# Neighbourhood attention in a four-layer backbone: where the projections of the next head pair stand, and when its weights and tables are asked for

**Profiler page.** One profiled execution on the slowest core, in us unless ns is written; L12 is line 12 of the kernel. 1 busy time (PEld: TensorE's weight loads), 2 busy tenths in 40 slices (PEclk: granted clock), 3 DMA queues, 4 the chain that ended last, 5 costly groups with the idle time before them and its releaser, 6 DMA issues.

```text
span 2775.7 us, 61408 instructions; the slowest of 8 cores (2740.1 to 2775.7 us)
## 1 busy us (share of the span) xinstructions
PE 2098.1 (76%) x19536; PEld 1436.9 (52%) x19536; DVE 1645.4 (59%) x3620; ACT 1467.8 (53%) x3202; POOL 1026.5 (37%) x963
## 2 busy tenths in 40 slices
PE   6778888676877878875777787787768888787674
PEld 5456556433555555554344565665335555555531
DVE  2445556578455556565694455565784666565566
ACT  3446566534456556554444565665344556555532
POOL 1345556558010100011584366556580011111148
PEclk9888888888989989986898898888889999898777
DMA  9534453454788889888744443434537989888954
GB/s 295 130 90 92 96 113 73 95 153 150 153 149 151 145 151 160 153 133 119 171 160 121 109 93 97 99 87 96 159 144 156 157 139 147 135 141 136 134 140 158
DMA packets 631226, 373.11 MB, mean 134 GB/s; under 512 B 563136, under 2 KB 563456, under 8 KB 630912
## 3 DMA queue, kind: packets, MB, share of 16 engines
q1 hardware_dynamic: 606480, 326.96, 53.7%
q0 software_dynamic: 22848, 37.96, 9.2%
q10 hardware_dynamic: 1584, 4.29, 0.5%
HBM read 219.32 MB, written 36.70 MB: 92 GB/s over the span
## 4 chain that ended last, share of the span: by engine, by line
PE 33%; DVE 17%; DMA 17%; issue 14%; ACT 7%; POOL 6%; SPq 5%; DVEq 1%; ACTq 0%; POOLq 0%
DMA arena<-arena 12%; PE psum L667 6%; PE psum L659 6%; PE psum L571 4%; DVE t L1232 3%; PE psum L578 3%; PE psum L742 3%; DMA xt<-xt 2%; PE psum L727 2%; DVE xt L1272 2%; DVE bst L1275 2%; ACT arena L961 2%; DVE t L1237 2%; PE psum L769 2%; POOL xt L1353 2%
## 5 line engine op out<-in xcount | busy, mean ns | idle before, releaser
L961 ACT ACTIVATE arena<-t,nm 128x832 bf16<-128x832 f32 (+1 forms) x544 | 512.7, 943 | 407.8 <-DVE nm L1232 174.3
L1232 DVE CUSTOM_DVE_ANT_0 t<-psum,arena 128x832 f32<-128x832 f32 x416 | 391.9, 975 | 170.9 <-PE psum L727 161.0
L1495 POOL TENSOR_TENSOR arena<-arena 128x512 bf16<-128x512 f32 (+1 forms) x72 | 86.7, 1204 | 1034.4 <-DVE arena L1208 1025.8
L742 PE MATMUL psum<-arena 128*128 128x64 bf16 (+1 forms) x3520 | 230.4, 202 | 145.4 <-DMA arena<-arena 143.6
L578 PE MATMUL psum<-arena,hT 128*128 128x256 bf16 x2304 | 306.9, 296 | 24.5 <-DVE lnb L1095 21.0
L769 PE MATMUL psum<-arena,UT 128*128 128x512 bf16 x1120 | 268.6, 400 | 46.9 <-DMA UT<-arena 23.6
L667 PE MATMUL psum<-arena,hT 128*128 128x128 bf16 x4480 | 302.7, 231 | 0.0
L742 PEld LDWEIGHTS psum<-arena 128*128 128x128 bf16 (+1 forms) x3520 | 180.2, 102 | 231.3 <-issue 179.0
L659 PE MATMUL psum<-hT,arena 128*128 128x512 bf16 (+1 forms) x1216 | 290.3, 389 | 0.0
L667 PEld LDWEIGHTS psum<-arena,hT 128*128 128x128 bf16 x4480 | 278.1, 104 | 16.2 <-issue 7.0
L578 PEld LDWEIGHTS psum<-arena,hT 128*128 128x128 bf16 x2304 | 237.6, 105 | 79.5 <-issue 32.5
(11 more groups left out here) (133 smaller groups left out, 3664.7 us busy)
## 6 DMA issues: line engine op xcount, KB each, us to landing
adaW<-ada_w SPq DMA_DIRECT2D x81, 512.0 KB, 4.4
xs<-arena SPq DMA_DIRECT2D x54, 512.0 KB, 2.9
arena<-natab SPq DMA_DIRECT2D x32, 640.0 KB, 7.4
xt<-xs SPq DMA_DIRECT2D x35, 512.0 KB, 4.1
lnb<-rope SPq DMA_DIRECT2D x32, 512.0 KB, 4.9
xt<-xt SPq DMA_DIRECT2D x128, 128.0 KB, 3.9
arena<-na_w_in POOLq DMA_DIRECT2D x64, 256.0 KB, 6.2
arena<-arena SPq DMA_TRANSPOSE x624, 3.9
```

What stands on the lines that cost most here:

```text
L742: ins = e.matmul(ps[6][:, o:o + 64], lhsT=PT[0:m, 3 * hp + (n - 1) % 3, c * 128:(c + 1) * 128], rhs=V[p % 2][0:m, v, hp * 64:hp * 64 + 64] ...
L961: e.activation(out=E[:, 2 * hp + (n + 1) % 2, 0:cols], in_=Sx[:, hp, 0:cols], func=AF.Exp, scale=-1.0, bias=nm[:, (n + 1) % T, hp:hp + 1], ...
L1232: e.tensor_tensor_reduce(out=Sx[:, hp, c0:c0 + m], in0=S[hp][:, c0:c0 + m], in1=tab[:, 2 * (p % 2) + hp, tc:tc + m], scale=-1.0, scalar=3. ...
```

**Old kernel.**

- median of 3 runs: 2788.47 us (2770.37 to 2842.15)
- the profiled execution: 2777.22 us
- span of its slowest core (core 6): 2775.7 us
- spans of the 8 cores: 2740.1 to 2775.7 us
- TensorE busy: 2098.1 us, 76%
- VectorE busy: 1645.4 us, 59%
- ScalarE busy: 1467.8 us, 53%
- GpSimd busy: 1026.5 us, 37%
- packets of the queue that carries the transposes, share of 16 DMA engines: 53.7%
- granted clock of TensorE, mean over the span: 0.863 (1 is 2.4 GHz, 0.5 is 1.2 GHz)

**Computes.**

```python
q, k, v, g = jnp.split(h_lat @ w_in, 4, axis=-1)          # h is 1024 wide, each of the four too
...
s_loc = jnp.einsum('bhqd,bhqkd->bhqk', q_r, k_g) + bias   # 8 rows x 16 columns of keys around the query
s_ctx = jnp.einsum('bhqd,bhcd->bhqc', q_r, kc)            # and all 256 context tokens
p = softmax(concatenate([s_loc, s_ctx]))
o = p_loc @ v_g + p_ctx @ vc
y = (from_heads(o) * jax.nn.silu(g)) @ w_out
```

**Change tried.**

`na_slots` gives every tile of a pair a list of units that TensorE works on between the scores and the product with V. The gate units move from `extra` at tiles 0, 4, 8, 12 (and 16) into this list at tiles 2, 6, 10, 14, and the fifth one of layer 1 to the last tile. The 512-token k, q and v units fill the other tiles in order. The 256-token units go to the two ends: k0 and, in layer 1, q0 to tile 0, v0 to the last tile. In layer 1 each tile then has 512 tokens of projection; in layer 3 tile 0 (k0 and k1) and tile 15 (v4 and v0) have 768. TensorE waits at the start of a pair for the keys and queries only, and for the values before the first product with V.

GpSimd asks for the k, q and v weights of pair p+2 one before each of `product(l, p, 1)`, `product(l, p, 2)` and `product(l, p, 3)`, waiting for the units of pair p. The gate weights stay at the start of the pair. The five output chunks move from pair 6 to the start of pair 7. SyncE asks for one table ahead of tile 2 and for the other ahead of tile 7.

```diff
@@ -347,6 +347,23 @@
         qb = range(0 if need(l) else 1, len(blocks))
         return [("k", p, b) for b in range(len(blocks))] + [("q", p, b) for b in qb] + [("v", p, b) for b in range(len(blocks))]
+    def na_slots(l, p):
+        big = [(kind, p + 1, b) for kind in "kqv" for b in range(1, len(blocks))] if p + 1 < NP else []
+        slots = []
+        for i in range(len(na_tiles(l))):
+            if i % 4 == 2 and i < 16:
+                slots.append([("g", p, i // 4)])
+            else:
+                slots.append([big.pop(0)] if big and (i or not need(l)) else [])
+        if p + 1 < NP:
+            slots[0] = [("k", p + 1, 0)] + ([("q", p + 1, 0)] if need(l) else []) + slots[0]
+            slots[-1].append(("v", p + 1, 0))
+        if need(l):
+            slots[-1].append(("g", p, 4))
+        assert not big
+        return slots
     def na_ring(l):
         tiles, groups = na_tiles(l), na_groups(l)
@@ -357,20 +374,17 @@
             for i in range(T):
                 n = p * T + i
                 ex = extra.setdefault(n, [])
-                if i % 4 == 0:
-                    ex.append(("g", p, i // 4))
-                elif i % 4 >= 2 and ada:
+                if i % 4 >= 2 and ada:
                     ex.append(ada.pop(0))
-            if p + 1 < NP:
-                for i, u in enumerate(na_units(l, p + 1)):
-                    main[p * T + i] = u
+            for i, us in enumerate(na_slots(l, p)):
+                main[p * T + i] = us
             for g in range(NG):
                 end = p * T + min(4 * g + 4, T)
                 extra.setdefault(end + 1, []).append(("u", p, g))
         assert not ada
         order = []
         for n in range(NP * T + 3):
-            order += [main[n]] if n in main else []
+            order += main.get(n, [])
             order += [u for u in extra.get(n, []) if u[0] != "sc1"]
         bank = {u: RING[i % len(RING)] for i, u in enumerate(order)}
         before = {u: order[i - len(RING)] for i, u in enumerate(order) if i >= len(RING)}
@@ -720,19 +734,22 @@
                         pe.wait_ge(v_m, l, n, 1)
                     if n + 1 == p * T and p:
                         pe.wait_ge(v_k, l, p, len(blocks) - 1)
-                        pe.wait_ge(a_prj, l, *na_units(l, p)[-1])
+                        pe.wait_ge(a_prj, l, "q", p, len(blocks) - 1)
                     for j, (c0, key, m) in enumerate(na_tile(t)[0]):
                         for hp in range(2):
                             hs = slice(hp * 64, hp * 64 + 64)
                             ins = e.matmul(S[hp][:, c0:c0 + m], lhsT=UT[hs, p, tk(t)], rhs=KT[p % 2][hs, key:key + m], start=True, stop=True)
                             if j == len(na_tile(t)[0]) - 1:
                                 ins.then_inc(*p_s(l, n + 1, hp))
-                if n in main:
-                    na_unit_free(l, before.get(main[n]))
-                    na_unit(l, main[n], ps[bank[main[n]]])
+                for unit in main.get(n, []):
+                    na_unit_free(l, before.get(unit))
+                    na_unit(l, unit, ps[bank[unit]])
                 if 0 <= n - 1 < N:
                     p, i = (n - 1) // T, (n - 1) % T
                     chunks = na_tile(tiles[i])[2]
+                    if i == 0:
+                        pe.wait_ge(a_prj, l, "v", p, 0)
+                        pe.wait_ge(a_prj, l, "v", p, len(blocks) - 1)
                     if i % 4 == 0 and n - 1:
                         pe.wait_ge(v_o, l, *((p, i // 4 - 1) if i else (p - 1, len(groups) - 1)))
                     for hp in range(2):
@@ -960,8 +977,9 @@
                             act.wait_ge(d_pt[hp][(n - 1) % 3], l, n - 1)
                         e.activation(out=E[:, 2 * hp + (n + 1) % 2, 0:cols], in_=Sx[:, hp, 0:cols], func=AF.Exp, scale=-1.0,
                                      bias=nm[:, (n + 1) % T, hp:hp + 1], accum_out=den[:, (n + 1) % T, hp:hp + 1]).then_inc(*a_e(l, n + 1, hp))
-                    if hp == 0 and n in main:
-                        na_unit(l, main[n], ps[bank[main[n]]])
+                    if hp == 0:
+                        for unit in main.get(n, []):
+                            na_unit(l, unit, ps[bank[unit]])
                 for unit in extra.get(n, []):
                     na_unit(l, unit, ps[bank.get(unit, 7)])
@@ -1456,18 +1474,17 @@
             stored(l - 1)
             e.memset(E[:, :, 832:896], 0.0).then_inc(*g_pad(l))
             for p in range(NP):
-                if 1 <= p < NP - 1:
-                    pool.wait_ge(p_prj, l, "g", p - 1, G - 1)
-                    na_weights(l, 2, p + 1)
                 for g in range(G):
-                    if g == G - (T + 3) // 4 + 3:
-                        if p + 2 < NP:
-                            pool.wait_ge(p_prj, l, *na_units(l, p + 1)[-1])
-                            for i in (1, 0, 3):
-                                na_weights(l, i, p + 2)
-                        elif p + 2 == NP:
-                            pool.wait_ge(p_prj, l, *na_units(l, p + 1)[-1])
-                            wout_chunks(l, range(0, 5))
+                    if g == 0 and 1 <= p < NP - 1:
+                        pool.wait_ge(p_prj, l, "g", p - 1, G - 1)
+                        na_weights(l, 2, p + 1)
+                    if 1 <= g <= 3 and p + 2 < NP:
+                        kind = "_kqv"[g]
+                        pool.wait_ge(p_prj, l, kind, p, 0 if kind == "v" and p else len(blocks) - 1)
+                        na_weights(l, "qkgv".index(kind), p + 2)
+                    if p == NP - 1 and g == 0:
+                        pool.wait_ge(p_prj, l, "v", p, 0)
+                        wout_chunks(l, range(0, 5))
                     if p == NP - 1 and g == 1:
                         pool.wait_ge(p_s, l, p * T - 1, 1)
                         pool.wait_ge(p_pv, l, p * T - 1, 1)
@@ -1595,9 +1612,9 @@
             tables(l, 1)
             for p in range(NP):
                 for i in range(T):
-                    if i == 2 and 1 <= p < NP - 1:
+                    if i in (2, 7) and 1 <= p < NP - 1:
                         sp.wait_ge(v_m, l, p * T - 1, 1)
-                        tables(l, p + 1)
+                        tables(l, p + 1, [i // 7])
                     n = p * T + i
                     cols = 128 * len(na_tile(tiles[i])[2])
                     for hp in range(2):
@@ -1611,9 +1628,9 @@
                         if unit[0] == "row":
                             ada(unit[1] + 2)
-        def tables(l, p):
-
-            for hp in range(2):
+        def tables(l, p, heads=range(2)):
+            for hp in heads:
                 i = 2 * (p % 2) + hp
                 e.dma_start(out=tab[:, i, :], in_=natab[l // 2, 2 * p + hp]).then_inc(*d_tab[i](l, p, by=16))
```

**Outcome.** The kernel now needs 3.2% less time.

The changed kernel takes **2687.3 us**, median of 4 runs (2682.7 to 2688.8); the kernel before, 2779.4. The ratio is 0.968 [0.963, 0.973]: faster, by some 90 us. The forecast was 2607, 170 us less, in a range of 2555 to 2710. The direction was right; little more than half of the gain came. The time lies above the forecast's own range (2555 to 2660); the stated one holds it because it took in the rival that let loads keep their price (2689).

A forecast was written before the change was run, and what follows sets the result against it. No engine fills the stage; the order of waits between engines bounds it. Steps of 824 us plus loads of 49 make 873 against 1043.3, 170 less, so 2607 us from 2777.2; range 2555 to 2710.

The forecast's parts named there:

- the forecast's own range: Whole kernel: 2555 us if no load shows, to 2660 with dearer loads and longer layer-1 edge steps; chance 0.72.
- the rival that let loads keep their price: Attention loads: gates are levelled but the 130.6 us of transpose waits remain instead of 49; 2689 us, chance 0.13.
- The steps: Tile steps of 14 attention pairs, both layers, priced by chains of waits and summed without loads: 824 us.
- The gate step: Tiles 2, 6, 10, 14: scores, exponential, tanh, product, next scores take 3.54 us; four make 14.2 us a pair.
- Loads: Attention stages: six single loads a pair, four weights and two tables, cost 3.5 us a pair, 49 us for 14 pairs.
- the nearest row: Trace row used to price a single load: behind a 512 KB conditioning load the product with V lost 0.34 us.
- the rule on turns: DMA engines serve queues in turn, a packet at a time; spreading loads would bring nothing, the sum 82 us higher.
- The last pairs: Pair 7 of each layer: time left unchanged, as gates drain less but the five output chunks come in.
- The rival of draining gates: Gate steps: each gate still costs 5.75 us instead of 3.54, 124 us in all, or 2731 us; chance 0.08.
- The signs: Attention trace: pairs 0 and 7 some 465 and 408 us apart, transpose waits 30 to 70 us, clock above 0.87.

**Why the prediction was right, and where it failed.**

**The steps** held in sum. They were forecast at 824 us and took 809.8 without loads; layer-1 pairs with rows 61.0 on average (62.7), layer-3 pairs without rows 53.9 (54.9). The gate step shown is 3.51 us (3.54). Single tiles missed by more: the second step of a layer-3 pair takes 4.2 us without loads, where 3.2 had been put. The chain of waits read from the earlier trace rows was the right one.

**The step that failed is Loads**, and in it the price. The forecast took 3.5 us a pair, 49 in all; the runs show 128. The total missed by 80.7 us (2687.7 - 2607). Of that, loads are +79 and steps -14; the stretches of 14 pairs thus miss by 65. Four readings led there.

- *The wrong load as the nearest row.* The earlier trace rows shows a conditioning load; a lone one makes the slowest transpose 0.4 us later (4.8 - 4.4), so the row's 0.34 was no bad price for it. A lone weight load makes it 1.6 later (6.0 - 4.4). Four of the six loads of a pair are weights, and they alone cost 64 us. I had taken 256 KB as no dearer, but that is only what is written; the earlier trace rows had 6.2 us from issue to landing for it, against 4.4.
- *Loads that were not counted.* The 49 us are for six loads a pair. The 30 conditioning loads in these stretches, up to four to each pair with rows, are in no term. They are part of the 71 us that tables and conditioning loads cost; their own share was not measured.
- *Slack read before the change.* The earlier trace rows lost 0.34 us in the old order, whose drains gave transposes time to land. The same single loads make exponentials wait 72 us in the old order and 153 in the new. In both kernels the k, q and v weights leave at about tiles 5.5, 9.5 and 13.5; in the old order these are the long steps, with medians of 5.75 to 6.3 us, and without loads the new ones take 3.1 to 3.5. Waits beside a weight load alone are 2.5 us a core in the old order and 21 in the new. That the drains are what hid them follows from the order of time, not from a run that restored a drain alone. The rival named it ("shorter steps leave transposes less slack"), and the forecast gave it 0.13.
- *Six single loads.* There are five places: gate weights and the first table go out within about a microsecond of each other at tile 2, as GpSimd asks for the gate weights behind the product of the last group. Waits beside both are some 50 us, the largest class. Parting them moved most of these waits to other loads and gained at best 14 us.

By the rule on turns of the Trainium skill (DMA: Bandwidth & Descriptors, Queues, rings and completion order), as the prediction reads it, spreading would bring nothing and the time would be 82 us higher. The time came out so, but not for that reason: spreading brings some 36 us in the old order and 28 in the new (2715.2 - 2687.3). The rival's sum was right, its mechanism half so: the waits are those of other, shorter and more frequent delays. That its sum fits to 2 us is in part luck, as the steps came out 14 us lower and everything outside them 15 us higher.

**The last pairs** were left unchanged and are not: from its first exponential to that of its last tile, pair 7 is 7.4 us longer over both layers (68.6 and 62.9 against 65.7 and 58.3), with the five chunks there. The burst was named and put at nothing. The remaining 8 us lie outside these stretches, most of it in the stage between the two layers; on the eight cores of this execution that stage varies by more (10 us).

**Gates.** The rival of draining gates did not come about, and the kernel with the gate behind the product shows what a late gate can cost: 104 us, near the 124 of that rival, though there a gate also waits behind late transposes, as in the step shown. But the product's wait for the tanh, forecast well under half of 109.3, is 75.2. In the clean step it is 0.94 us, once a gate; this part is inherent in the chain of 3.51 us, and I should have counted it: 72 gates at 0.94 are 68 us, as the kernel without loads shows:

```profile
DVE arena L1207 <- ACT arena L953: 68.0, 72, 2.3
```

**The signs.** The clock in layer 1 is above 0.87 (0.91). Mid-pair steps over 4 us stand almost only behind loads: without loads, the median of each is at most 3.9 us, but for the 4.2 at the first tiles of a pair of layer 3. No wait for a bank or for a late v0 of note appeared (0.2 us in all ahead of a projection). The first exponentials were to be 465 and 408 us apart and are 497.9 and 440.1. The sign that was to show the forecast wrong, waits for transposes over 100 us, came.

Open: why a weight load takes longer to land than a conditioning load that reads as many bytes; how much of the 24 us of ScalarE's conditioning loads is the earlier issue of transposes and how much the queue; how the 30 us of the tables at tiles 4 and 12 divide.

**What to carry to other kernels.**

Price each transfer by its own kind, and by the slack that its waiters will have after the change: levelling a pipeline takes away the idle steps that hid landings, so a load read as free before is not free after. Two edits can be worth nothing apart and much together, as the even tiles and the gate ahead of the product were; here the chains gave the sum of both well (824 us for 809.8), and the expectations for either alone, by chains too, both missed. Compare like with like: the slowest of several transposes beside a load with the slowest of as many without one. Look also at what stands ahead of a transfer in its issuer's own order, which the time from issue to landing leaves out. Once steps are level, where loads leave, and who asks for them, is worth another 50 us here.

**What was not expected of the hardware.**

A weight load from GpSimd's queue, 512 KB read and 256 KB written, made the slowest transpose land at 6.0 us, a conditioning load of 512 KB from SyncE's at 4.8; without a load it is 4.4. Halving the weight load took only 0.8 us off that (5.2). A load on the transposes' own queue had a price that no time to landing shows: the transpose behind it left 1.58 us after its exponential, not 0.36. And a stall is paid twice: behind 3.18 us in which TensorE stood for a transpose, its granted clock was at 0.50 (1.2 GHz) and a unit took 3.59 us, not 1.90.
